# Rope operands of the latent attention's scores padded with zeros to 128 rows

### What is the reference?

```python
def mla_branch(cq, ckv, k_rope, g_q, w_uq, g_kv, w_ukv):
    q = (rms_norm_2(cq, g_q) @ w_uq).reshape(B, S, MLA_HEADS, MLA_QK)
    q_nope = q[..., :MLA_NOPE]                                   # 128
    q_rope = apply_rope(q[..., MLA_NOPE:], cos[:, None, :], sin[:, None, :])   # 64
    ...
    k_rope = apply_rope(k_rope, cos, sin)
    def one_block(args):
        qn, qr, i = args
        s = (jnp.einsum('bqhd,bkhd->bhqk', qn, k_nope)
             + jnp.einsum('bqhd,bkd->bhqk', qr, k_rope)).astype(jnp.float32) * scale
        s = jnp.where(kpos[None, :] <= qpos[:, None], s, NEG)
        p = jax.nn.softmax(s, axis=-1).astype(v.dtype)
        return jnp.einsum('bhqk,bkhd->bqhd', p, v)
```

### What does the change do?

The views `krT` and `qrT` now span all 128 partitions. Once, after the key's rope part is transposed, POOL writes zeros to partitions 64 to 127 of both. ACT still writes only partitions 0 to 63. The score matmuls over `qrT` and `krT` keep their text, and with it take 128 rows of operands where they took 64.

```diff
@@ -177,7 +177,7 @@
-        krT, qrT = pT[0:ROPE, 1, 0:SEQ], s_sb[0:ROPE, 1, 0:SEQ]
+        krT, qrT = pT[:, 1, 0:SEQ], s_sb[:, 1, 0:SEQ]
@@ -559,6 +559,9 @@
             pool.wait_ge(acc_free[1], credits["acc_free1"] + 16 + 4 + 3)
             rope(stage_r, KR[:], kr_staged)
             pool.wait_ge(kr_T, 1)
+            for rope_T in (krT, qrT):
+                nc.gpsimd.memset(rope_T[ROPE:P, :], 0.0).then_inc(pool_step, 1)
+            pool.wait_ge(pool_step, T.ready(pool_step, 2))
 
             def stage_mla(h):
@@ -668,7 +671,7 @@
                     if kind == "mla":
-                        nc.scalar.activation(qrT, PS[0:ROPE, B_S1, 0:SEQ], ACT.Copy)
+                        nc.scalar.activation(qrT[0:ROPE, :], PS[0:ROPE, B_S1, 0:SEQ], ACT.Copy)
@@ -873,7 +876,7 @@
             act.wait_ge(kr_T, 1)
-            nc.scalar.activation(krT, PS[0:ROPE, B_O, 0:SEQ], ACT.Copy).then_inc(kr_ready, 1)
+            nc.scalar.activation(krT[0:ROPE, :], PS[0:ROPE, B_O, 0:SEQ], ACT.Copy).then_inc(kr_ready, 1)
```

### What does the profiler show before the change?

One profiled execution on the slowest core, in us unless ns is written; L12 is line 12 of the kernel. 1 busy time (PEld: TensorE's weight loads), 2 busy tenths in 40 slices (PEclk: granted clock), 3 DMA queues, 4 the chain that ended last, 5 costly groups with the idle time before them and its releaser, 6 DMA issues.

```text
span 1999.4 us, 30270 instructions
## 1 busy us (share of the span) xinstructions
PE 1921.9 (96%) x9674; PEld 1603.0 (80%) x9674; DVE 1360.1 (68%) x1838; ACT 1050.0 (53%) x1687; POOL 104.6 (5%) x181
## 2 busy tenths in 40 slices
PE   7999999999999999999889998999999999999998
PEld 5887887778787777777678777888888888888886
DVE  5677775667777745556777776777777776655555
ACT  5544545554445454446664444556656665544444
POOL 1000001101000013320000000000000000000000
PEclk9999999999999999999999998999999999999999
DMA  7788776578788854336557976577777766555554
GB/s 255 268 292 263 244 260 219 178 244 302 259 290 285 287 167 116 112 125 213 187 194 261 316 248 219 184 244 231 241 230 242 231 220 189 178 186 192 190 192 144
DMA packets 236729, 444.80 MB, mean 222 GB/s; under 512 B 14190, under 2 KB 110027, under 8 KB 235259
## 3 DMA queue, kind: packets, MB, share of 16 engines
q1 hardware_dynamic: 235242, 434.39, 66.0%
q0 software_dynamic: 1424, 9.63, 1.2%
HBM read 439.72 MB, written 4.24 MB: 222 GB/s over the span
## 4 chain that ended last, share of the span: by engine, by line
PE 83%; DVE 6%; ACT 4%; DMA 3%; issue 3%; SPq 1%; DVEq 0%; ACTq 0%
PE PS L1659 51%; PE PS L1969 16%; PE PS L1970 8%; DMA ada_raw<-in_w_ada 3%; PE PS L1690 1%; ACT w_hi L621 1%; DVE arena L1075 1%; PE PS L1748 1%; PE PS L1751 1%; DVE w_lo L1025 1%; PE PS L1734 1%; PE PS L1759 1%; DVE s_sb L1190 1%; PE PS L1688 1%; DVE smx L1198 0%
## 5 line engine op out<-in xcount | busy, mean ns | idle before, releaser
L1025 DVE TENSOR_TENSOR w_lo<-raw,w_hi 128x1024 fp32r<-128x1024 f32 x618 | 755.4, 1224 | 490.3 <-ACT w_hi L621 483.2
L1659 PE MATMUL PS<-w_hi,aT 128*128 128x512 f32 (+1 forms) x3264 | 1049.0, 395 | 16.8 <-ACT arena L757 7.8
L621 ACT ACTIVATE w_hi<-raw 128x1024 fp32r<-128x1024 f32 x618 | 653.6, 1059 | 654.1 <-PE PS L1659 431.9
L1659 PEld LDWEIGHTS PS<-w_hi,aT 128*128 128x128 f32 x3264 | 614.5, 189 | 158.4 <-issue 12.5
L1659 PE MATMUL PS<-w_lo,aT 128*128 128x512 f32 (+1 forms) x1632 | 635.3, 389 | 0.0
L1969 PE MATMUL PS<-aT,w_hi 128*128 128x512 f32 x1408 | 489.3, 394 | 0.3 <-DVE aT L1154 0.3
L1970 PE MATMUL PS<-aT,w_lo 128*128 128x256 f32 x1408 | 390.2, 277 | 0.0
L1659 PEld LDWEIGHTS PS<-w_lo,aT 128*128 128x128 f32 x1632 | 308.6, 189 | 58.8 <-issue 0.2
L1969 PEld LDWEIGHTS PS<-aT,w_hi 128*128 128x128 f32 x1408 | 264.0, 188 | 61.9 <-DVE aT L1154 0.5
L1075 DVE SCALAR_TENSOR_TENSOR arena<-ada_raw,silu_c,arena 128x1024 f32<-128x1024 f32 x192 | 246.5, 1284 | 42.2 <-DMA ada_raw<-in_w_ada 42.1
L1970 PEld LDWEIGHTS PS<-aT,w_lo 128*128 128x128 f32 x1408 | 264.3, 188 | 0.2 <-issue 0.2
(11 more groups left out here) (212 smaller groups left out, 1268.4 us busy)
## 6 DMA issues: line engine op xcount, KB each, us to landing
raw<-in_w_in SPq DMA_DIRECT2D x256, 512.0 KB, 4.1
ada_raw<-in_w_ada SPq DMA_DIRECT2D x192, 512.0 KB, 4.9
raw<-in_w_up SPq DMA_DIRECT2D x176, 512.0 KB, 3.5
raw<-in_w_down SPq DMA_DIRECT2D x88, 512.0 KB, 3.9
raw<-in_w_out SPq DMA_DIRECT2D x32, 512.0 KB, 5.3
raw<-in_w_o SPq DMA_DIRECT2D x32, 512.0 KB, 5.2
raw<-in_w_uq SPq DMA_DIRECT2D x18, 512.0 KB, 5.2
raw<-in_w_ukv SPq DMA_DIRECT2D x16, 512.0 KB, 4.2
```

Source lines behind the costliest of these rows:

```text
L621: nc.scalar.activation(w_hi[:, m % RING, :], raw[:, m % RING, :], ACT.Copy).then_inc(hi_ready, 1)
L1025: nc.vector.tensor_tensor(w_lo[:, m % RING, :], raw[:, m % RING, :], w_hi[:, m % RING, :].bitcast(F32), ALU.subtract).then_inc(lo_ready, 1)
L1659: mm = pe.matmul(dst, l, r, start=first and j == 0, stop=last and j == 2)
```

### How fast was the old version?

| | |
|---|---|
| median of 3 runs | 1999.19 us (1998.39 to 2001.27) |
| profiled execution | 2001.09 us, its span 1999.4 us |
| PE busy | 1921.9 us (96%), 9674 matmuls |
| PE weight loads busy | 1603.0 us (80%) |
| DVE, ACT, POOL busy | 1360.1 us (68%), 1050.0 us (53%), 104.6 us (5%) |
| granted clock, mean | 0.988 |
| chain that ended last, by engine | PE 83%, DVE 6%, ACT 4%, DMA 3% |

### Did it help?

The edit saved 0.58% of the run time.

With the zeros the kernel took 1986.63 us (median of 5 runs) where the one before took 1999.46 us beside it: a ratio of 0.9942, with a 95% interval of 0.9931 to 0.9952, so 9.6 to 13.8 us less. The forecast was 1989 us, from 1986 to 1993.

The account below looks back on a forecast made before the run. The prediction took TensorE to bound the latent attention stage. Saving 0.62 us in each of 16 heads gave 10 us, with the memsets hidden, so 1989 us was forecast, from 1986 to 1993.

Parts of the forecast that it names:

- PE sets the stage: In the 150 us of latent attention, TensorE is busy all the time, so shortening its stream shortens the stage.
- The excess in a head: From a head's first score matmul to the next weight panel: 1.99 us against 1.26 of streaming, 0.73 us too much.
- What comes back of it: Of each head's 0.73 us, 0.62 is saved, as one boundary into the panel may stay; 10 us over 16 heads.
- The additions: Two POOL memsets of 64 x 256, made once before POOL's long wait for the stage, are hidden.
- The other side: Gaps at the rope matmuls belong to changed operands and accumulation, so nothing is saved: 2000 us; within 0.2% had chance 0.07.

### Why was the prediction right, and where it was too small?

Six arrangements of the same score matmuls, in the stage where PE is never idle. A change is one between 128 and 64 rows from a matmul to the next:

| rows of a head's matmuls, and of the panel behind | changes | a head lasts | kernel, ratio to before |
|---|---|---|---|
| 128, 64, 128, 64, panel 128 (before; with zeros alone too) | 4 | 9.23 us | 1; zeros alone 0.9995 (0.9968 to 1.0021) |
| 128, 128, 64, 64, panel 128 (output wrong, timing alone) | 2 | 8.84 us | 0.9962 (0.9934 to 0.9990) |
| 128, 128, 128, 64, panel 128 | 2 | 8.84 us | 0.9942 (0.9916 to 0.9968) |
| 128, 64, 64, 128, panel 128 | 2 | 8.88 us | 0.9955 (0.9929 to 0.9980) |
| 128, 96, 128, 96, panel 128 | 0 (96 beside 128) | 8.46 us | 0.9919 (0.9891 to 0.9946) |
| all 128 (the change) | 0 | 8.47 us | 0.9942 (0.9931 to 0.9952) |

The intervals of the ratios overlap from row to row, so the length of a head, read from the trace, decides.

**The main cause.** Before the change every head made TensorE go from 128 rows to 64 and back twice, and at these four changes it lost 0.19 us each on average (0.76 / 4). With the zeros there is no such change, a head takes 8.47 instead of 9.23 us, and 16 heads x 0.76 = 12.2 us; in the trace the stage is 12.3 us shorter, and the medians differ by 12.8 us (9.6 to 13.8). With half of the changes left, in three different arrangements, the heads lasted 8.84, 8.84 and 8.88 us, half of the way; with 64 rows kept and only the order turned (128, 64, 64, 128) that was so too, so it is the change of rows that costs and not the 64-row matmul. Not every difference of rows does: with 96 rows beside 128 a head lasted 8.46 us. The weight loads show where the time is lost: at a change the load begins only with its own matmul, after up to 0.33 us of idle time, and between the score matmuls of like rows it begins 0.1 to 0.2 us ahead of it. The rope loads had 7.2 us of such idle time before the change, 0.8 after. The Trainium skill says in "TensorEngine Tiling (Array Packing)", under Key Properties, that a change of the tiling mode, unlike a change of tile within a mode, drains TensorE. For a change between 128 and 64 rows this case agrees, in that the load does not run ahead there, at 0.19 us each.

**PE sets the stage: right.** PE was busy for all of the 150 us before and after the change, and the 740 matmuls from the first head's transposes to behind the last head's scores took 134.1 us where they had taken 146.4. The weights of the panels, made by ACT and DVE, kept up with heads that were 0.76 us shorter: no idle time of PE appeared in the stage.

**The excess in a head: right.** It was put at 0.73 us over the streaming time of the score matmuls. To the second matmul of the panel it was 2.32 us before and is 1.54 now, 0.78 us less. The estimate of 0.21 us for a pass of 256 columns holds: two of them now stand 0.43 us from start to start.

**What comes back of it: too small.** Only 0.62 of the 0.73 us was counted, since one boundary, the return into the panel, might stay. It did not stay: that return was a change from 64 to 128 rows like the others. The panel's load idled for 0.33 us there, in 16 heads 5.3 us, and with the change 0.7 us of such idle time are left ahead of the panels' loads. A head gained 0.76 us, and the sum was 12.2 and not 10 us. The median lies 2.4 us below the one forecast, inside the range and near its low end.

**The additions: right.** The two memsets took 0.31 us each, near 631 us of the trace, 63 us before POOL stages the first head. With the zeros written and the matmuls left on 64 rows the kernel was as slow as before (a ratio of 0.9995) and its heads lasted 9.23 us. The longer weight loads, 191 instead of 184 ns, left no idle time of PE.

**The other side: refuted.** That the gaps belong to the change of operands or to the accumulation would have left the time at 2000 us. The operands and the accumulation are the same with 128 rows, and the gaps are gone.

**What the profiled execution gave back.** From the first head's transposes to behind the last head's scores, counted by matmuls, the trace is 12.3 us shorter (146.4 to 134.1), more than the span's 11.1. In the windowed attention behind it, counted in the same way, 1.9 us were lost in the part that ran from 903 to 927 us before the change, and 0.9 came back further on. This is a stretch of that part (busy time of PE, PEld, DVE, ACT and POOL, granted clock, DMA share, GB/s), first of the changed kernel, then of the one before:

```profile
902.00:909.00 7.00, 4.24 (x22) 3.15 (x23) 6.45 (x15) 6.92 (x16) 0.00 (x0) 0.88 0.45 157
```

```profile
914.00:921.00 7.00, 4.28 (x25) 3.30 (x26) 6.45 (x15) 6.92 (x15) 0.00 (x0) 1.00 0.47 162
```

In both traces PE was busy for only part of these 7 us (4.24 and 4.28). With the change the granted clock then stood at half (1.2 GHz) for 3.4 us from 907.3 us on; before, it stayed at full speed (2.4 GHz) at this place of the work. The trace with zeros to row 96 has the same 3.4 us at half there and lost 2.2 us; the traces of the four other variants tried have no such spell there and lost 0.7 us at most. So the clock is the likely cause of the 1.9 us. No run changed it by itself.

### What carries over to other kernels?

Where PE is the limit, look in the timeline for matmuls on 64 rows among matmuls on 128: if the start-to-start time exceeds the streaming time and the weight load begins only with its matmul, each change between 128 and 64 rows costs about 0.2 us here. Fill the short operand with zeros, to 96 rows or to 128, if both operands have spare partitions; if not, set the 64-row matmuls side by side, for which reversing the order in every second tile was enough and brought half of the gain here. Close one tile's accumulation before the next one in the same bank opens: with the two interleaved, the output was wrong here. Count every change, the one back into the work behind included.

### What did the runs show of the hardware?

- A matmul on 96 rows beside ones on 128 costs no gap: the head lasts 8.46 us, and starts stand 0.22 and 0.23 us apart as with 128. Why 96 go with 128, and where between 64 and 96 rows the cost sets in, no run here shows.
- A change from 128 to 64 columns of weights and back shows no gap either: six transposes, four with 128 and two with 64 columns of weights, and one panel matmul take 0.89 us from 821.40 to 822.29, and 6 x 0.11 + 0.23 us of streaming are 0.89 (the four with 128 columns take 0.44, and panel matmuls with nothing else between them start 0.23 apart). The Trainium skill lists 128 rows by 64 columns as a mode of its own (TensorEngine Tiling (Array Packing), Available Configurations); if these transposes ran in that mode, its drain does not show in this trace.
- A change of rows cost about the same whatever columns stood around it: two changes cost 0.37 to 0.41 us in each of the three arrangements.
